# Half of an FFN modulation product placed between the memory output projection and the norm's transposes

### Which function is being tuned?

```python
def first_block(...):
    for layer in range(DEPTH):                      # 2
        ...
        xa = memory_cross_attention(x, mem, mem_wq[layer], mem_wkv[layer], mem_wo[layer])
        x = layer_norm(DEEPNORM_ALPHA * x + xa, ln_g[layer, 1], ln_b[layer, 1])
        ff = swiglu(x, ffn_w_gu[layer], ffn_w_down[layer])   # hidden width 2816
        ...

def second_block(...):
    sc, scc = jax.nn.silu(c), jax.nn.silu(c_ctx)[None]
    for i in range(DEPTH):
        mods = sc @ ada_w[i] + ada_b[i]             # 1024 x 6144
        cmods = scc @ ada_w[i] + ada_b[i]
        ...
```

### What was edited?

In the order of the weights the four units of modulation half (1, 0) move from behind the first gate and up blocks to a place between the memory output projection's units and the first gate unit, in both layers. TensorE's program runs that half directly behind the second halves of the memory output projection, ahead of the norm's transposes, and no longer behind block 0. These transposes take banks 4 and 5 in place of a rotation over banks 4 to 7, since the half's sum stays in bank 6 until its other half is added behind block 1.

```diff
         halves_first(("mem_o", layer), w["mem_wo"][layer])
+        ada_half(layer, 1, 0)
         for b in range(0, FFN, UN):
             n = min(UN, FFN - b)
             block(("gate", layer, b // UN), w["ffn_w_gu"][layer], b, b + n)
             block(("up", layer, b // UN), w["ffn_w_gu"][layer], FFN + b, FFN + b + n)
-            if b // UN < 4:
+            if 0 < b // UN < 4:
                 ada_half(layer, 1 + b // UN // 2, b // UN % 2)
...
-            def norm_T(i):
+            def norm_T(i, two_banks=None):
...
-                        b = side_bank(("xT", i, t, h))
+                        b = open_bank(("xT", i, t, h), two_banks + h) if two_banks else side_bank(("xT", i, t, h))
...
                 second_halves(("mem_o", layer))
-                norm_T(n0 + 1)
+                ada_rows(layer, 1, 0)
+                norm_T(n0 + 1, two_banks=4)
...
-                    if b < 4:
+                    if 0 < b < 4:
                         ada_rows(layer, 1 + b // 2, b % 2)
```

### What did one profiled run look like?

The page is one execution under the profiler, slowest core; times in us unless marked ns, Lnnn a source line. Parts: engine busy times, 40 slices in busy tenths (PEclk is TensorE's granted clock), DMA queues, the critical chain, the costliest instruction groups (busy, mean ns, idle before and its releaser), DMA issues.

```text
span 2570.9 us, 31126 instructions
## 1 busy us (share of the span) xinstructions
PE 2194.1 (85%) x12134; PEld 1410.9 (55%) x12134; DVE 767.1 (30%) x1442; ACT 609.1 (24%) x889; POOL 741.6 (29%) x624
## 2 busy tenths in 40 slices
PE   7988889989798899989798999999989876565655
PEld 6866778878686779765455444444447542121211
DVE  4844220123522211356643122222246530000001
ACT  3534323433633234211332000000011410000000
POOL 7736346778372577810300000000010100000000
PEclk9989889999899899999898999999989887878776
DMA  8324658754146487341102899999972149999996
GB/s 265 132 83 163 213 172 293 244 177 148 66 164 231 162 292 273 125 178 66 66 1 98 331 421 422 422 422 422 421 267 100 65 182 421 421 422 422 422 422 278
DMA packets 171521, 635.92 MB, mean 247 GB/s; under 512 B 10040, under 2 KB 16440, under 8 KB 122120
## 3 DMA queue, kind: packets, MB, share of 16 engines
q1 hardware_dynamic: 168368, 623.79, 62.9%
q0 software_dynamic: 2608, 9.25, 1.4%
q10 hardware_dynamic: 424, 1.22, 0.1%
HBM read 633.17 MB, written 1.05 MB: 247 GB/s over the span
## 4 chain that ended last, share of the span: by engine, by line
PE 65%; DMA 16%; DVE 10%; ACT 3%; POOL 3%; issue 3%; SPq 1%; DVEq 0%; ACTq 0%
PE bank L1207 16%; PE bank L544 8%; PE bank L546 8%; PE bank L545 8%; DMA ring<-in_w_up 7%; PE bank L1038 4%; DMA ring<-in_w_down 3%; PE bank L1161 3%; DMA ring<-in_w_gate 3%; PE bank L1221 3%; POOL ring_r L1371 3%; PE bank L1231 3%; PE bank L720 2%; DMA ring<-in_ffn_w_gu 2%; PE bank L1047 2%
## 5 line engine op out<-in xcount | busy, mean ns | idle before, releaser
L1371 POOL TENSOR_TENSOR ring_r<-ring,ring_r 128x512 fp32r<-128x512 f32 (+1 forms) x544 | 674.7, 1279 | 384.1 <-ACT ring_r L1467 323.4
L1207 PE MATMUL bank<-ring,arena 128*64 128x512 f32 (+1 forms) x3024 | 586.4, 710 | 180.0 <-DMA ring<-in_w_up 60.6
L544 PE MATMUL bank<-ring_r 128*128 128x256 f32 (+1 forms) x1504 | 469.6, 312 | 41.4 <-DVEq L1945 27.5
L1207 PEld LDWEIGHTS bank<-ring,arena 128*64 128x64 f32 (+1 forms) x3024 | 175.0, 141 | 571.2 <-issue 555.7
L546 PE MATMUL bank<-xT_r,ring_r 128*128 128x256 f32 x1248 | 358.6, 287 | 0.0
L545 PE MATMUL bank<-ring_r 128*128 128x256 f32 x1248 | 357.3, 286 | 0.0
L1467 ACT ACTIVATE ring_r<-ring 128x2048 fp32r<-128x2048 f32 (+1 forms) x138 | 253.0, 1839 | 401.2 <-PE bank L546 205.1
L544 PEld LDWEIGHTS bank<-ring_r 128*128 128x128 f32 x1504 | 293.7, 195 | 67.6 <-DVEq L1945 30.1
L546 PEld LDWEIGHTS bank<-xT_r,ring_r 128*128 128x128 f32 x1248 | 244.4, 196 | 0.0
L545 PEld LDWEIGHTS bank<-ring_r 128*128 128x128 f32 x1248 | 243.3, 195 | 0.9 <-issue 0.7
L1400 POOL TENSOR_TENSOR arena<-const 128x1024 f32<-128x1024 f32 x6 | 12.1, 2021 | 667.2 <-DVEq L1945 595.2
(11 more groups left out here) (322 smaller groups left out, 2621.2 us busy)
## 6 DMA issues: line engine op xcount, KB each, us to landing
ring<-in_w_down SPq DMA_DIRECT2D x128, 1024.0 KB, 18.5
ring<-in_w_up SPq DMA_DIRECT2D x126, 1024.0 KB, 18.1
ring<-in_w_gate SPq DMA_DIRECT2D x124, 1024.0 KB, 16.5
ring<-in_ada_w SPq DMA_DIRECT2D x48, 1024.0 KB, 6.5
ring<-in_ffn_w_gu SPq DMA_DIRECT2D x40, 1024.0 KB, 5.3
ring<-in_ffn_w_down SPq DMA_DIRECT2D x20, 1024.0 KB, 5.1
ring<-in_mem_wkv SPq DMA_DIRECT2D x16, 1024.0 KB, 5.1
ring<-in_w_in SPq DMA_DIRECT2D x16, 1024.0 KB, 14.2
```

Source lines behind the costliest of these rows:

```text
L544: pe.matmul(dst, w_hi, v_hi, start=first, stop=False)
L1207: mm = pe.matmul(dst[nb][W * j:W * j + W, :], src[:, 2 * q + c, W * j:W * j + W], rooms[j][:, c, UN * nb:UN * nb + UN], start=(q == c == 0 ...
L1371: pool.tensor_tensor(lo[:, c], whole[:, c], hi_of(u)[:, c, 0:n], ALU.subtract).then_inc(*signal("w_lo", (u, c)))
```

### What were the times without the change?

| | us |
|---|---|
| median of 3 runs | 2575.14 |
| lowest, highest | 2575.08, 2576.99 |
| the profiled execution | 2572.74 |
| its span in the profile | 2570.9 |
| TensorE busy in it | 2194.1 (85%) |
| GpSimd busy | 741.6 (29%) |
| VectorE busy | 767.1 (30%) |
| ScalarE busy | 609.1 (24%) |

### What was predicted before the run?

Bound in turn by the norm (VectorE, with ScalarE's root) and the FFN (TensorE, one late unit): +9.9 - 9.1 = +0.8 us a layer, plus 0.7 for loads; twice 1.5 is +3, so 2578 us, 8 in 10 between 2568 and 2587.

### Faster or slower?

The edit hardly moved the run time (+0.36%).

| | before | after |
|---|---|---|
| median of 7 runs, us | 2575.14 | 2583.62 |
| lowest, highest | 2572.47, 2578.07 | 2581.76, 2590.40 |
| the profiled execution's span | 2570.9 | 2580.0 |
| TensorE busy | 2194.1 | 2187.2 |

The ratio is 1.0036, with a 95% interval of 1.0024 to 1.0048: the changed kernel is slower by some 9 us. It does the same work in the same number of instructions, and TensorE is busy a little less.

What follows compares the result with a forecast made beforehand.

Steps and rivals of the forecast that it cites:

- the likeliest side: Whole kernel's time: a change within 0.2%, given 0.45, against 0.17 for faster and 0.38 for slower.
- The modulation half fills a gap of TensorE: Behind the memory output projection: the half runs in idle time, from 339.0 to 342.7.
- The first up unit's load waits for the half: Before the norm's root: half ends at 342.7, load lands at 348.4, ScalarE's copy ends at 350.3, ahead of the root.
- The norm slips by 9.9 us: Norm, transposes and FFN start in each layer: later by some 9.9 us, as the root waits for the copy.
- Four loads released together may make the first land later: Loads freed by the half: the first may land a little later, raising each layer's sum from +0.8 to +0.7 more.
- The FFN wins 9.1 us in each layer: FFN behind block 0: 7.5 us from the late second gate block's unit and about 1.6 from the clock.
- the 1.6 us for the halved clock: FFN behind the late unit: about 1.6 us saved per layer, as the clock was 0.50 for some 3 us.
- The other side: First up unit loaded and copied early, root hardly waits: most of 9.1 us stays per layer, 2575 - 16 = 2559 us.

### Why was the prediction right in its mechanism and short in its sum?

The main cause of the 9 us: ScalarE's program has the copies of the FFN's first three units, two gate units and the first up unit, ahead of the norm's square root, and the change put these units behind the modulation half in the ring, so that their loads came late. The root waited 11.8 us for nothing of its own, and the FFN began 11.6 and 11.2 us later in the two layers, while it won only 8.0 and 5.3 us behind that. With the root moved ahead of these copies the changed kernel took 2562.2 us instead of 2583.6, while the same reordering of the kernel before took 2573.5 against 2576.1, no difference beyond its interval. With the root ahead of the up unit's copy alone, and still behind the two gate units' copies, it took 2576.6 us: of the 11.8 us in layer 0, 9.0 stayed, the table load between copy and root included. The wait for the half itself, through the up unit's load, is thus the last 2.8 us of that delay. The larger part comes with the gate units: four places later in the ring, their loads are released only as the projection's last units are read.

The time came out within the range (2568 to 2587), above the forecast 2578 and on the side that was given 0.38, slower by over 0.2%; the likeliest side had been no change. The losses were forecast too small and the gains too large.

- *The modulation half fills a gap of TensorE and is no work on the path there.* Right: it ran from 337.66 for 3.62 us, directly behind the projection, and TensorE then idled for 10 us all the same.
- *The first up unit's load waits for the half, its copy for the load, the root for the copy.* Right, link by link: the half ends at 341.28, the load lands at 346.8, the copy ends at 348.8. What it left out is that the gate units' copies had become nearly as late.
- *The norm slips by 9.9 us, from 340.4 to the copy's end.* Too small: 11.6 and 11.2. The forecast ended with the copy, but a load of ScalarE's function table, 1.28 us, comes between copy and root. It stood there before too, from 338.19 to 339.47, when the root's input was not yet there, and so cost nothing. The Trainium skill, "ScalarE: Activation LUTs", What ACT_TABLE_LOAD costs, gives about 1.28 us for the load itself, which the trace matches, and 1.38 us of draining beside it; here the copy ended 0.01 us before the load began and the root began 1.30 us after it did, so no drain shows, and the 1.30 us measured are the price. Nor was 340.4 the root, which ran at 339.70; VectorE had work of its own until just ahead of the reciprocal that uses the root. Measured from the same point of the projection that reciprocal came 10.8 us later, and from it to the first gate product the transposes' two banks cost another 0.8.
- *Four loads released together may make the first land later, +0.7 us.* No row stood behind this term, and the traces do not show it: the first up unit's load took 5.52 us in layer 0 and 5.07 in layer 1, and it had been priced at 5.7.
- *The FFN wins 9.1 us in each layer: the half no longer runs behind block 0, the second gate block's unit is no longer late there, and the clock no longer falls.* This is the step that failed: 8.0 us in layer 0 and 5.3 in layer 1. Of the 9.1, 7.5 were counted from the end of block 0 up to the product at 383.66. But that product is the first one with the unit's last chunk; products with its other chunks had run while GpSimd was still at work, and so had some transposes, and the changed kernel has to run these too. In the 8 us from 376 on TensorE was idle for 1.46 us; with the half's 3.6 us that makes 5.1 to be won and not 7.5. And the 1.6 us for the halved clock were charged to both layers, though rows had been read from layer 0 alone. The windows of the kernel before show the clock at 1.00 behind the same late unit in layer 1 (first two rows), against 0.50 in layer 0 (last row; columns: stretch, its length, busy us of TensorE, its weight loads, VectorE, ScalarE and GpSimd, clock, DMA share, GB/s):

```profile
899.00:906.30 7.30, 6.16 (x49) 2.78 (x48) 1.40 (x2) 5.97 (x5) 4.99 (x4) 1.00 0.76 219
906.30:908.00 1.70, 1.69 (x14) 1.69 (x15) 0.00 (x0) 0.33 (x1) 1.30 (x2) 1.00 1.02 389
...
385.00:387.00 2.00, 2.00 (x11) 2.00 (x11) 0.00 (x0) 1.32 (x1) 2.00 (x2) 0.50 1.05 403
```

The rest of the gap between the layers is in part the clock at the FFN's start, which was 0.50 in layer 0 for 5.3 us before and 3.8 after, and in layer 1 for 4.0 and 4.8.

- *The transposes' two banks* had no place in the sum. With the two banks alone the kernel before needed 0.8 us more for each norm, and its time did not move measurably (2573.8 against 2576.1).
- *The other side: 2559 us if the root hardly waits.* It did not come about, but with the root put first the changed kernel took 2562.2 us, so this price was close: 14 us below the kernel before, forecast 16.

### What carries over to other kernels?

Filling an idle stretch of one engine is free only if what the filler holds (here ring slots) is not what a third engine waits for ahead of its next work on the path. Before work is moved in a ring of loads, go through each in-order engine's program at that place and ask what stands in front of the instruction that the path needs, and when that instruction's operands will now arrive. A gain read from one layer's rows should be read in the other layer too before it is doubled.

### What was not expected of the hardware?

In the kernel before, TensorE's granted clock fell from 1.00 to 0.50 (from 2.4 to 1.2 GHz) behind the late unit of layer 0, at 384 us, and stayed at 1.00 behind that of layer 1, although TensorE had been idle for 1.46 us of the 8 ahead in the first case and 1.14 us of 7.3 in the second. The idle time alone does not tell the cases apart. With ScalarE's roots and copies reordered in the kernel before, the clock fell in layer 0 behind 1.53 us of idle in 7.9, and stayed up in layer 1 behind 1.86 us in 7.7. With the two banks alone it stayed up in layer 0 too, behind 1.57 us in 8.5. The stretch from the first gate product to the load of the third gate block took 50.3 and 50.0 us in the two cases in which the clock fell there, and 47.1 to 48.2 us in the other four with the half at its old place. In the six with the half moved TensorE did not idle in this stretch, and it took 42.2 to 43.0 us. What decides between the two clocks here stays open.
